# A decoder layer on eight cores: the delta rule's output tiles turned by SyncE's transposing transfers instead of by TensorE and ScalarE

**Profiler page.** One profiled execution on the slowest core, in us unless ns is written; L12 is line 12 of the kernel. 1 busy time (PEld: TensorE's weight loads), 2 busy tenths in 40 slices (PEclk: granted clock), 3 DMA queues, 4 the chain that ended last, 5 costly groups with the idle time before them and its releaser, 6 DMA issues.

```text
span 940.3 us, 20509 instructions; the slowest of 8 cores (929.0 to 940.3 us)
## 1 busy us (share of the span) xinstructions
PE 847.9 (90%) x6864; PEld 537.7 (57%) x6864; DVE 554.1 (59%) x1030; ACT 472.6 (50%) x1116; POOL 204.9 (22%) x465
## 2 busy tenths in 40 slices
PE   0275989989998999999999999999999999999996
PEld 0232556565564556555466665766766766666763
DVE  1166899999999999878434353442535334353412
ACT  1466978977687878567432333323333332333311
POOL 6042353443333344224100010010100000010000
PEclk9887999999999999999999999999999999999998
DMA  8999967422025333309994021110212012021101
GB/s 168 163 204 178 167 116 123 91 47 43 6 36 124 46 47 46 46 7 153 169 184 85 12 90 25 62 40 13 91 23 91 12 34 79 12 90 23 46 1 45
DMA packets 57174, 71.50 MB, mean 76 GB/s; under 512 B 18800, under 2 KB 44528, under 8 KB 57072
## 3 DMA queue, kind: packets, MB, share of 16 engines
q0 software_dynamic: 32352, 38.82, 28.6%
q1 hardware_dynamic: 24720, 31.37, 11.6%
HBM read 96.93 MB, written 8.39 MB: 112 GB/s over the span
## 4 chain that ended last, share of the span: by engine, by line
PE 71%; DMA 8%; issue 7%; ACT 6%; DVE 6%; another core or an unknown queue 1%; POOL 1%; DVEq 0%; ACTq 0%; POOLq 0%; SPq 0%
PE pb L1091 24%; PE pb L1120 18%; PE pb L923 15%; PE pb L935 6%; DMA arena<-w_in 5%; DMA arena<-arena 2%; ACT arena L1148 2%; DVE arena L1417 2%; PE pb L1033 1%; DMA arena<-x 1%; ACT arena L1140 1%; PE pb L1023 1%; DVE arena L1502 1%; PE pb L1014 1%
## 5 line engine op out<-in xcount | busy, mean ns | idle before, releaser
L923 PE MATMUL pb<-arena 128*128 128x512 bf16 x896 | 223.8, 388 | 16.8 <-DMA arena<-w_in 10.8
L1091 PE MATMUL pb<-arena 128*128 128x256 bf16 x2048 | 230.3, 274 | 6.0 <-ACT arena L1148 3.9
L1120 PE MATMUL pb<-arena 128*128 128x512 bf16 x1008 | 222.6, 379 | 0.0
L1091 PEld LDWEIGHTS pb<-arena 128*128 128x128 bf16 x2048 | 200.3, 98 | 38.9 <-issue 9.7
L1547 DVE TENSOR_TENSOR arena<-arena 128x512 bf16<-128x512 f32 x128 | 87.5, 692 | 162.6 <-ACT arena L1299 162.6
L1120 PEld LDWEIGHTS pb<-arena 128*128 128x128 bf16 x1008 | 98.6, 98 | 112.3
L1299 ACT ACTIVATE arena<-pb 128x512 f32<-128x512 f32 x128 | 76.3, 596 | 158.9 <-PE pb L1091 141.7
L923 PEld LDWEIGHTS pb<-arena 128*128 128x128 bf16 x896 | 80.8, 99 | 96.2 <-issue 27.6
L1417 DVE SCALAR_TENSOR_TENSOR arena<-arena 128x512 f32<-128x512 f32 x144 | 106.3, 753 | 20.2 <-ACT arena L1191 16.8
L1597 POOL TENSOR_SCALAR arena<-arena 128x1 f32<-128x1 f32 x64 | 12.7, 199 | 475.4 <-DVE arena L1555 229.6
L1137 ACT ACTIVATE arena<-arena 128x1024 bf16<-128x1024 f32 x16 | 16.9, 1057 | 85.5 <-DVE arena L1377 85.5
(11 more groups left out here) (176 smaller groups left out, 1156.3 us busy)
## 6 DMA issues: line engine op xcount, KB each, us to landing
arena<-x SPq DMA_DIRECT2D x32, 512.0 KB, 5.4
arena<-w_ff POOLq DMA_DIRECT2D x16, 1024.0 KB, 22.6
arena<-w_ada POOLq DMA_DIRECT2D x12, 1024.0 KB, 15.8
out<-arena SPq DMA_DIRECT2D x15, 512.0 KB, 2.9
arena<-w_in POOLq DMA_DIRECT2D x7, 1024.0 KB, 80.5
arena<-w_out POOLq DMA_DIRECT2D x2, 1024.0 KB, 15.0
arena<-b_ada SPq DMA_DIRECT2D x4, 256.0 KB, 14.1
arena<-w_post SPq DMA_DIRECT2D x2, 256.0 KB, 22.7
```

What stands on the lines that cost most here:

```text
L923: i = pe.matmul(ps, lhsT=lhsT, rhs=rhs, start=(kc == 0), stop=(kc == 7))
L1091: i = pe.matmul(pbanks[n % 2][:, j * 256:(j + 1) * 256], lhsT=w[:, kc, c0:c0 + 128], rhs=yT[:, kc, g * 256:(g + 1) * 256], start=(kc == 0) ...
L1120: i = pe.matmul(pbanks[2 + 2 * t + nh], lhsT=hidT[b % 2][:, f, t * 128:(t + 1) * 128], rhs=ff2_s[:, fc, nh * 512:(nh + 1) * 512], start=(f ...
```

**Starting point.**

- time, median of 3 runs: 940.7 us (939.19 to 944.19)
- profiled execution, its time: 941.79 us
- its span, slowest core (core 2): 940.3 us
- spans of all cores: 929.0 to 940.3 us
- busy: TensorE / VectorE / ScalarE / GpSimd: 90% / 59% / 50% / 22%

**Reference program.**

```python
h = rmsnorm(x, pre_mix_norm_w[l]) * (1.0 + sc_m) + sh_m
# token_mixer(h):
proj = h @ w_in
...
o = gated_delta_rule_chunked(q, k, v, g, beta)       # 4 heads x 128
zg = jax.nn.silu(z...)
o_dn = (rmsnorm(o, dn_norm_w) * zg).reshape(bsz, seq, D_DN)
y_sc = s_b * causal_depthwise_conv(s_c * s_h, sc_conv_w)
y = jnp.concatenate([o_dn, y_sc], axis=-1) @ w_out
...
x = x + g_m * rmsnorm(y, post_mix_norm_w[l])
# then the MLP
y = jnp.square(jax.nn.relu(h @ w_ff1[l])) @ w_ff2[l]
x = x + g_f * rmsnorm(y, post_ffn_norm_w[l])
```

**Modification.** Blocks `tro` (TensorE) and `oc` (ScalarE) go. SyncE waits for `onz` and issues a transposing transfer from the tile's buffer `on` into `ocatT`, with a semaphore of its own for each tile modulo 6. The output projection of tile t waits for it, and so does `x0` of tile t+3, as `on` shares its buffer with `X`. GpSimd's weight load 3 of the second MLP matrix waits for the last three transfers. In the scheduler the transfer is a block of SyncE with 0.6 us of busy time and 3.0 us to landing; the first two residual row loads (`xb`) are made blocks of the same list. As the scheduler's input differs, the order of the other blocks may differ too.

```diff
-PE_MARKS += ["s1", "pr", "s3", "o", "tro"]
+PE_MARKS += ["s1", "pr", "s3", "o"]
...
-ACT_MARKS += ["vn", "Sb", "sq", "oc"]
+ACT_MARKS += ["vn", "Sb", "sq"]
...
-            P.add("pe", ("op", t, nh, 0), 0.855, u, behind=[("act", "dn", t, 0, "oc"), ("dve", "op", 0, 0, 0)] + [("dve", "sc", t // 4 * 4 + c, 2, 2) for c in range(4)], listed=order, takes=ring)
+            P.add("pe", ("op", t, nh, 0), 0.855, u, behind=[("sp", "dn", t, 0, "oc"), ("dve", "op", 0, 0, 0)] + [("dve", "sc", t // 4 * 4 + c, 2, 2) for c in range(4)], listed=order, takes=ring)
...
-        dn("pe", "x0", 0.23, [("dve", "W0")], [("pe", "dn", t - NSET, 0, "tro")] if t >= NSET else [], takes=["x0"])
+        dn("pe", "x0", 0.23, [("dve", "W0")], takes=["x0"])
+        if t >= NSET:
+            also(("pe", "dn", t, 0, "x0"), [("sp", "dn", t - NSET, 0, "oc")])
...
-        dn("pe", "tro", 0.24, [("dve", "onz")])
-        dn("act", "oc", 0.48, [("pe", "tro")])
+        dn("sp", "oc", 0.6, [("dve", "onz")])
+        P.blocks[("sp", "dn", t, 0, "oc")] = P.blocks[("sp", "dn", t, 0, "oc")][:7] + (3.0,)
...
+        P.add("sp", ("xb", t, 0, 0), 0.6, u, behind=[("act", "ln", NT - 1, 0, 2), ("pe", "ht", NT // 2 - 1, 0, 1)], listed=prior("sp", "xb", t, 0, 0), extra=5.0)
...
+        def o_landed(eng, t):
+
+            eng.wait_ge(o_turned[t % (2 * NSET)], 16 * (t // (2 * NSET) + 1))
...
-                        pe_at.wait_ge(*act_mark(idx, "oc"))
+                        o_landed(pe_at, idx)
...
                     elif step == "x0":
                         pe_at.wait_ge(*dve_mark(t, "W0"))
+                        if t >= NSET:
+                            o_landed(pe_at, t - NSET)
...
-                    elif step == "tro":
-                        pe_at.wait_ge(*dve_mark(t, "onz"))
-                        t_free(T0_USE, T0_USE.index(("dn", t)), True)
-                        for hs in heads():
-                            i = pe.transpose(ptbs[0][:, hs], B.on[:, hs], ident)
-                        i.then_inc(inc, 1)
...
-                    elif step == "oc":
-                        act_at.wait_ge(*pe_mark(t, "tro"))
-                        act.copy(out=ocatT[:, 0:4, t * 128:(t + 1) * 128], in_=v4(ptbs[0][:, 0:512])).then_inc(inc, 1)
...
-                pool_at.wait_ge(*act_mark(t, "oc"))
+                o_landed(pool_at, t)
...
+                elif kind == "xb":
+                    sp_at.wait_ge(ln_row, NT)
+                    sp_at.wait_ge(ht_pe, NT // 2)
+                    sp.dma_start(out=XB[idx], in_=x_d[idx * 128:(idx + 1) * 128, :]).then_inc(xb_in[idx], 16)
+                elif kind == "dn":
+                    sp_at.wait_ge(*dve_mark(idx, "onz"))
+                    sp.dma_start_transpose(out=ocatT[:, 0:4, idx * 128:(idx + 1) * 128], in_=DNS[idx % NSET].on).then_inc(o_turned[idx % (2 * NSET)], 16)
```

More of the change, by code:

```diff
@@ L308, in plan @@
         g = t // GT
-        spot = {"pe": None, "act": None, "dve": None, "pool": None}
+        spot = {"pe": None, "act": None, "dve": None, "pool": None, "sp": None}
         def dn(eng, m, busy, behind=(), listed=(), takes=(), gives=()):
@@ L318, in dn @@
                 at[1].append(("t1", ("tr" if m == "kdec" else "tv", t)))
[L319 to L322, removed]
             chain = [spot[eng]] if spot[eng] else []
@@ L386, in plan @@
         u = -500 + t
+        P.add("sp", ("xb", t, 0, 0), 0.6, u, behind=[("act", "ln", NT - 1, 0, 2), ("pe", "ht", NT // 2 - 1, 0, 1)], listed=prior("sp", "xb", t, 0, 0), extra=5.0)
         P.add("dve", ("lnb", t, 0, 0), 0.1, u, behind=[("act", "op", t, 1, 2), ("dve", "op", t, 1, 3)] + [("pe", "ssq", NT - 1, 0, 1)], listed=prior("dve", "lnb", t, 0, 3))
         P.add("pool", ("lnb", t, 0, 1), 0.95, u, behind=[("dve", "lnb", t, 0, 0)], listed=prior("pool", "lnb", t, 0, 5))
-        P.add("dve", ("lnb", t, 0, 2), 1.5, u, behind=[("pool", "lnb", t, 0, 1), ("act", "ln", NT - 1, 0, 2), ("pe", "ht", NT // 2 - 1, 0, 1)], listed=[("dve", "lnb", t, 0, 0)])
+        P.add("dve", ("lnb", t, 0, 2), 1.5, u, behind=[("pool", "lnb", t, 0, 1), ("sp", "xb", t, 0, 0)], listed=[("dve", "lnb", t, 0, 0)])
         P.add("dve", ("lnb", t, 0, 3), 1.5, u, behind=[("dve", "lnb", t, 0, 2)])
@@ L450 @@
         RING_DONE[(_kind, _idx, _part)] = 5 + len(RING_DONE)
-    if (_kind == "ht" and _idx != 1) or (_kind == "lnb" and _idx == 0) or (_kind == "dn" and _step == "tro"):
+    if (_kind == "ht" and _idx != 1) or (_kind == "lnb" and _idx == 0):
         T0_USE.append((_kind, _idx))
@@ L673, in build_program @@
         hT_dve = sem("hT_dve")
+        o_turned = [sem("o_turned%d" % i) for i in range(2 * NSET)]
         halo_set = sem("halo_set")
@@ L852, in t_free @@
                     pe_at.wait_ge(hT_act if act_side else hT_dve, 4 * (j + 1))
-                elif was == "dn":
-                    pe_at.wait_ge(*act_mark(j, "oc"))
                 elif was in ("tr", "tv"):
@@ L1098, in pe_program @@
                         for t2 in range(NT - NSET, NT):
-                            pe_at.wait_ge(*act_mark(t2, "oc"))
                             pe_at.wait_ge(*dve_mark(t2, "onz"))
@@ L1785, in sp_program @@
                     load_b({4: 10, 5: 11}[idx])
[L1786 to L1790, removed]
+            sp_at.wait_ge(ring_pe, ring_done("op", NT - 1, 1))
+            for t in range(2, 4):
                 sp.dma_start(out=XB[t], in_=x_d[t * 128:(t + 1) * 128, :]).then_inc(xb_in[t], 16)
```

**Estimate beforehand.** The prediction took VectorE (94% busy) and TensorE (91 to 97%), interleaved in one fixed order, to bound the mixer. It summed 940.7 - 3 + 0.5 to 1 = 938.5 us, range 932 to 948.

**After the run.** Slower: a run takes 2.1% more time than it did.

The changed kernel took 962.5 us against 942.3 us of the kernel before in the same sessions: ratio 1.0209, 95% interval 1.0185 to 1.0234. It is about 20 us slower. A time here is the median of all runs of a kernel; ratios and mean spans are of fast runs, in which neither die was slowed by a lower clock.

The account below looks back on a forecast made before the run.

Parts of the forecast that it names:

- no change as the likeliest case: Whole kernel: time within 0.5% of before, chance 0.43, against 0.32 faster and 0.25 slower by over 0.5%.
- the sum itself: Whole kernel: 940.7 us before, less 3 us saved, plus 0.5 to 1 us, gives 938.5 us.
- Saved: 3.5 us of TensorE: Mixer: 16 groups of four transposes removed, 0.22 us of TensorE each; 2 to 3.5 us gained on the path.
- The landing time, 3.1 us "with the queues busy": Mixer: a transposing transfer lands after 3.1 us, so an output tile comes some 2 us later, more beside weight loads.
- The reuse of three buffers: Mixer: tile t+3's first inversion product waits for tile t's transfer to read its buffer; can cost tenths of a us each time.
- The way to the other side: Mixer: transfers of 4 us or more hold TensorE 0.7 us for each of 13 tiles: 947 us; slower case's chance 0.25.
- The last tiles hidden behind 27.64 us of output projection: Mixer's end: the last tiles' later transfers should be hidden, as TensorE still has 27.64 us of output projection.
- SyncE's one order holding back row loads: SyncE's queue: row loads and transfers go in one order, so a late tile can delay a row load; no separate size.

**Why the prediction was wrong.**

The prediction was 938.5 us, range 932 to 948, with no change as the likeliest case. The kernel took 962.5 us, against 942.3 us of the kernel before.

**The main cause is the new order of the blocks.** The step that failed is the sum itself: 940.7 us less about 3 us saved, plus 0.5 to 1 us for waits. It has no term for the order of the blocks: what the scheduler does with a changed input was put at nothing without a reason. Orders of all engines come from a scheduler that runs on the blocks' assumed times, and the diff changes its input. With the transfers kept and only the old order put back the kernel took 946.6 us, ratio 1.0068 instead of 1.0209, so 13 of the 20 us are the order by the slowest core, and 16 by the mean span of the cores. With the old turns on TensorE for tiles 0 to 11 and the new order kept it still took 957.3 us. The largest part is one block: the MLP's first row transposes were placed ahead of tile 15's and held both PSUM banks for transposes; the last product of the delta rule started at 470.4 us instead of 437.4 (means of the cores), the last weight loads went out 34 us later (486.4 against 452.1 us) and were in the way of the MLP's first transfer, which took 9.0 us instead of 3.1. Keeping that one block behind tile 15's transposes brought the changed kernel to 953.2 us, ratio 1.0131, and the MLP from 443.9 to 435.9 us. That the new order came out so bad is partly chance: with a landing of 2.0 us instead of 3.0 assumed for the transfers, the scheduler does not place that block early.

**Saved: 3.5 us of TensorE, counted at 2 to 3.5 us on the path.** The 64 transposes and the copies are gone. Whether the 3.5 us came back could not be seen: in the old order, where nothing else is changed, the kernel was about 6 us slower.

**The landing time, 3.1 us "with the queues busy", was misread.** The row was the median over a stretch whose first part was busy, and the one transfer in it was issued at 511.8 us, when the weight loads had ended (DMA share 0.04 from 504 to 508 us and 0.01 from 508 to 512 us). The row for busy queues stood beside it, 12.2 us for row loads. Measured: 2.4 to 2.5 us with no weight load under way, but for one of 4.6 us, and 4.2 to 12.4 us beside a 1 MB weight load (slowest core). Holding two loads back in the old order brought two transfers of one core from 4.9 and 8.2 us to 2.4. The Trainium skill, "DMA: Bandwidth & Descriptors", section "Queues, rings and completion order", says that each DMA engine takes packets in turn from the queues that have work; by that rule a transfer slows down beside a load on another queue. The trace agrees as to the slowing; the turns themselves no run shows.

**The reuse of three buffers, "can cost tenths each time".** In the changed kernel it cost 3.8 to 8.0 us by core, 3.6 to 6.6 us of it in one wait at a tile whose transfer met a load, and nothing at most tiles. Then came a lower clock: on the slowest core TensorE did 0.28 us of work from 205 to 210 us and was granted half the clock from 210 to 215 us. The way to the other side that the prediction named, transfers that hold TensorE at the buffers, 947 us, is near what the old order with transfers measured (946.6 us). That is partly luck: the waits were 3.6 to 6.0 us by core, most of it in one lump, and not 0.7 us for each of 13 tiles, 9 us in all.

**The last tiles hidden behind 27.64 us of output projection.** The transfer of tile 15 itself was hidden, with 16.42 us of projection behind its last product. But what waits for that tile is not only the projection: GpSimd's last weight loads do, and the prediction did not follow them into the MLP. By the following figures what hurt was how late the tile itself was. On core 0 these loads went out at 448.2 us in the kernel before, at 465.4 us in the old order with transfers (GpSimd waited 14.9 us for tile 15's transfer) and at 484.2 us in the changed kernel; the MLP took 435.7, 435.6 and 445.0 us.

**SyncE's one order holding back row loads.** No such wait stood out: ScalarE waited 19.5 us for row loads in the whole kernel, 20.3 before.

What stays open: with the bank-holding block put behind tile 15's transposes, the mixer of the new order still ends 8 us later than that of the old (487.1 against 479.1 us). Holding one weight load back gave 3.4 us of this and moving tile 0's output projection later 3.0 us, each alone; whether the two add, and what costs the rest, no run shows.

**What to carry to other kernels.**

Where a scheduler or a priority list fixes the order, a change of one block is a change of the whole order: compare the two orders on every engine, first of all the holders of scarce buffers or banks, before the durations are added up. A small change of an assumed duration can move a block by tens of us, so one order tells little of the next. Price a transfer's landing by rows taken while the other queues are as full as they will be at its new place, and follow everyone who waits for it, loads for the next stage too. A wait of several us on an otherwise busy TensorE is to be counted with the slower stretch behind it.

**What the runs showed of the hardware.**

- On the slowest core of the changed kernel a transposing transfer of 128x512 bf16 within the core's memory landed in 2.4 to 2.5 us with no weight load under way (one in 4.6 us) and in 4.2 to 12.4 us beside a 1 MB weight load of GpSimd's queue; one of 128x1024 in 3.1 us, and in 4.8 to 12.4 us beside such loads.
- After a pause of 5.2 us TensorE's granted clock was 0.50 in the next 5 us; eight 512-column matmuls took 3.41 us where they take 1.73 us.
